# Hybrid decoder layer: B's projection units one tile further ahead, with three buffers for B's Q

## What was changed

B's units for tiles 0 and 1 stand in the last A stage, from step 2 on, and those of tile T+2 in tile T (T < 6). The pieces that bring the rotated rows move with them. B's Q has three buffers, the new one at byte 24576 of the arena, where cache keys of the sample lay before; its waits follow. The semaphore of the rotated rows is split in two, and the first cos/sin tables of B are loaded at the start of stage (3, 0) and not in the last one.

```diff
--- before.py
+++ after.py
@@ -181,9 +181,12 @@
                 for k, T, at in where:
                     unit(base + at, k, j + 1, T, 0)
             else:
-                for k, x, at in (("RBQ", 0, 12), ("BK", 0, 13), ("BV", 0, 14), ("BQ", 0, 15), ("BKT", 0, 16), ("BQ", 1, 17), ("BQ", 2, 18)):
-                    unit(base + at, k, x, 0, 0)
-                piece(base + 19, "qrot", 0)
+                for k, x, T, at in (("RBQ", 0, 0, 2), ("BQ", 0, 0, 4), ("BQ", 1, 0, 5), ("BQ", 2, 0, 6), ("RBQ", 0, 1, 7), ("BQ", 0, 1, 9), ("BQ", 1, 1, 10),
+                                    ("BQ", 2, 1, 11), ("BK", 0, 0, 12), ("BV", 0, 0, 13), ("BKT", 0, 0, 14), ("BK", 0, 1, 16), ("BV", 0, 1, 17),
+                                    ("BKT", 0, 1, 18)):
+                    unit(base + at, k, x, T, 0)
+                piece(base + 9, "qrot", 0)
+                piece(base + 14, "qrot", 1)
             if (j, H) == (2, 1):
                 piece(base + 2, "q3", 0)
             if (j, H) == (3, 0):
@@ -194,11 +197,11 @@
         for i in range(4):
             add_set(_tile_groups(T, 1), kind="B", j=i, T=T, H=T // 4)
             gates.append((len(steps) - 1, ("BG", i, T, 0)))
-        if T < 7:
-            for at, u in ((0, ("RBQ", 0, T + 1, 0)), (0, ("BQ", 0, T + 1, 0)), (1, ("BQ", 1, T + 1, 0)), (2, ("BQ", 2, T + 1, 0)),
-                          (3, ("BK", 0, T + 1, 0)), (4, ("BKT", 0, T + 1, 0)), (5, ("BV", 0, T + 1, 0))):
+        if T < 6:
+            for at, u in ((0, ("RBQ", 0, T + 2, 0)), (0, ("BQ", 0, T + 2, 0)), (1, ("BQ", 1, T + 2, 0)), (2, ("BQ", 2, T + 2, 0)),
+                          (3, ("BK", 0, T + 2, 0)), (4, ("BKT", 0, T + 2, 0)), (5, ("BV", 0, T + 2, 0))):
                 fill.setdefault(base + at, []).append(u)
-            piece(base + 3, "qrot", T + 1)
+            piece(base + 3, "qrot", T + 2)
         if T:
             for n, at in enumerate((2, 3, 4, 4, 5, 6, 6, 7)):
                 fill.setdefault(base + at, []).append(("O", 0, T - 1, n))
@@ -354,7 +357,7 @@
     spq = [place(30720 + 1024 * i, [128, 512], BF16) for i in range(2)]
     rbB = place(144928, [128, 512], F32)
 
-    QTB = place(32768, [128, 2, 4, 512], BF16)
+    QTB = [place(o, [128, 4, 512], BF16) for o in (32768, 24576, 36864)]
     KTB = place(40960, [128, 4, 512], BF16)
     V1B = place(49152, [128, 16, 128], BF16)
     vst = [place(57344 + 1024 * i, [128, 512], BF16) for i in range(2)]
@@ -461,7 +464,7 @@
     m_mi = [tally("mix_tile_in%d" % i, 16) for i in range(2)]
     m_rst = [tally("rope_rows_out%d" % i, 16) for i in range(2)]
     m_rq = [tally("q_rope_rows_in%d" % i, 32) for i in range(2)]
-    m_rqb = tally("b_q_rope_rows_in", 64)
+    m_rqb = [tally("b_q_rope_rows_in%d" % i, 64) for i in range(2)]
     m_rows0 = [tally("first_rows_in%d" % t, 64) for t in range(4)]
     m_v0 = [tally("first_v1_in%d" % t, 16) for t in range(4)]
     m_vst = tally("v_rows_out", 16)
@@ -623,7 +626,7 @@
             m_rq[n].add((3, n, "rot"))
             m_rq[n].add((3, n))
         if kind == "qrot":
-            m_rqb.add(n)
+            m_rqb[n % 2].add(n)
         if kind == "rope":
             for o in range(2 if n == "B" else 1 if n < 3 else 0):
                 m_sd.add((w, "rot%d" % o))
@@ -734,7 +737,7 @@
     def q_block(st, h, q, n):
         rows = slice(64 * h, 64 * h + 64)
         if st["kind"] == "B":
-            return by_query(QTB[rows, st["T"] % 2, st["j"], :], 1, q, n)
+            return by_query(QTB[st["T"] % 3][rows, st["j"], :], 1, q, n)
         if st["d"] == 16:
             return QT[rows, st["H"] * 2048:(st["H"] + 1) * 2048].rearrange("p (t r m q) -> p r q t m", t=4, r=4, m=32)[:, st["r"], q]
         return by_query(QT[rows, st["T"] * 512:(st["T"] + 1) * 512], st["d"], q, n)
@@ -904,7 +907,7 @@
         if st["kind"] == "B":
             if ("rows", "B", st["T"]) not in seen:
                 seen.add(("rows", "B", st["T"]))
-                e.wait_ge(m_rqb.sem, m_rqb.at[st["T"]])
+                e.wait_ge(m_rqb[st["T"] % 2].sem, m_rqb[st["T"] % 2].at[st["T"]])
                 e.wait_ge(m_ea.sem, m_ea.at[("BKT", 0, st["T"], 0)])
         elif st["kind"] == "acc":
             if ("rows", "acc", st["T"]) not in seen:
@@ -1063,13 +1066,15 @@
                 c, n = ((0, 512), (512, 256), (768, 512))[j]
                 e.copy(out=hsB[0:NS, c:c + n], in_=bank[0:NS, 0:n]).then_inc(m_ea.sem, 1)
         elif kind == "BQ":
-            if T >= 2:
-                e.wait_ge(m_sc.sem, m_sc.at[last_step[("B", T - 2)]])
+            if T >= 3:
+                e.wait_ge(m_sc.sem, m_sc.at[last_step[("B", T - 3)]])
+            elif T == 2:
+                e.wait_ge(m_sc.sem, m_sc.at[last_step[(False, 3, 1)]])
             elif T == 1:
-                e.wait_ge(m_sc.sem, m_sc.at[last_step[(False, 3, 1)]])
+                e.wait_ge(m_un.sem, m_un.at[LASTSP])
             else:
                 e.wait_ge(m_sc.sem, m_sc.at[last_step[(False, 3, 0)]])
-            e.copy(out=QTB[:, T % 2, j, :], in_=bank[:, :]).then_inc(m_ea.sem, 1)
+            e.copy(out=QTB[T % 3][:, j, :], in_=bank[:, :]).then_inc(m_ea.sem, 1)
         elif kind == "BKT":
             if T >= 4:
                 e.wait_ge(m_sc.sem, m_sc.at[last_step[("B", T - 3)]])
@@ -1613,8 +1618,8 @@
             e.wait_ge(m_ea.sem, m_ea.at[u])
             for h in range(2):
                 for c in range(3):
-                    e.dma_start(out=QTB[64 * h + 16 + 16 * c:64 * h + 32 + 16 * c, T % 2, 3, :],
-                                in_=QTB[64 * h:64 * h + 16, T % 2, c, :]).then_inc(m_qsp.sem, 16)
+                    e.dma_start(out=QTB[T % 3][64 * h + 16 + 16 * c:64 * h + 32 + 16 * c, 3, :],
+                                in_=QTB[T % 3][64 * h:64 * h + 16, c, :]).then_inc(m_qsp.sem, 16)
         elif kind in ("K", "BK"):
             n = KU.index(u)
             if n + 2 < len(KU):
@@ -1682,7 +1687,7 @@
             for h in range(2):
                 for x in range(2):
                     src = t_rotb[n].rearrange("(x h i f) t -> x h f i t", x=2, h=2, i=4)[x, h]
-                    e.dma_start(out=QTB[64 * h + 8 * x:64 * h + 8 * x + 8, n % 2, :, :], in_=src).then_inc(m_rqb.sem, 16)
+                    e.dma_start(out=QTB[n % 3][64 * h + 8 * x:64 * h + 8 * x + 8, :, :], in_=src).then_inc(m_rqb[n % 2].sem, 16)
         elif kind == "rope":
             e.wait_ge(m_sd.sem, m_sd.at[(w, 5)])
             if n == "B":
@@ -1762,8 +1767,8 @@
         for u in LEAD:
             sp_unit(e, u)
         for i in range(NV):
-            if i == last_step[("A", 3, 4, 1)] + 1:
-                e.wait_ge(m_pv.sem, m_pv.at[i - 1])
+            if i == STEP0[(3, 0)]:
+                e.wait_ge(m_ed.sem, m_ed.at[(("RQ", 0, 7, 0), 2)])
                 for t in range(2):
                     e.dma_start(out=cs[t].rearrange("p x f -> p (x f)"), in_=dc["CS"][t]).then_inc(m_csb[t].sem, 16)
             st = ended(i - 3)
```

## The program it belongs to

```python
parts = []
for _, d in ((128, 1), (512, 4), (2048, 16)):          # mixer A, 8 heads of 64
    m, den, o = _band_partial(_dilate(qa, d), _dilate(ka, d), _dilate(va, d))
    parts.append((_undilate(m, b, s, d), _undilate(den, b, s, d), _undilate(o, b, s, d)))
oa = _merge(parts)                                     # weighted by the softmax denominators
m, den, o = _band_partial(qb, kb, vb)                  # mixer B, 8 query and 2 KV heads, window 128
ob = _merge([(m, den, o)], sink)                       # with a learned sink for each head
mix = jnp.concatenate([oa * jax.nn.silu(ga), ob * jax.nn.silu(gb)], axis=-1)
y = _layer_norm(ALPHA * x + jnp.einsum('bse,ed->bsd', mix, w_o), ln_g, ln_b)
```

## Where the time went without the edit

| | |
|---|---|
| median of three runs | 1015.38 us (1014.04 to 1015.38) |
| the profiled execution | 1019.75 us |
| its span on the slowest core | 1018.1 us (cores: 998.4 to 1018.1) |
| TensorE matmuls busy | 807.9 us, 79% |
| VectorE busy | 625.4 us, 61% |
| ScalarE busy | 607.2 us, 60% |
| DMA moved | 131.25 MB, 129 GB/s |

### Profiler output for the unedited kernel

How to read it: one execution, slowest core, us unless ns; L and a number is a source line. 1 busy time by engine, 2 the same in 40 slices (tenths; PEclk the granted TensorE clock), 3 DMA queues, 4 the chain that set the end, 5 groups by cost and what they waited for, 6 DMA issues and landing times.

```text
span 1018.1 us, 24993 instructions; the slowest of 8 cores (998.4 to 1018.1 us)
## 1 busy us (share of the span) xinstructions
PE 807.9 (79%) x8695; PEld 477.3 (47%) x8788; DVE 625.4 (61%) x1282; ACT 607.2 (60%) x989; POOL 50.9 (5%) x78
## 2 busy tenths in 40 slices
PE   2769679769779779688788879698999878788765
PEld 1546436536546537456465544254444433334322
DVE  0224355766575756576856555358765787777786
ACT  1437257647557657367676867467666546565662
POOL 1000000111010101000000000000000000000000
PEclk9879789979889979899989899799999899999888
DMA  9968833767674676755354326326443655542443
GB/s 157 168 133 188 173 87 73 115 138 124 150 140 86 118 140 120 198 96 111 79 142 116 89 64 176 103 71 177 134 157 94 184 135 146 153 125 81 145 139 133
DMA packets 139510, 131.25 MB, mean 129 GB/s; under 512 B 63244, under 2 KB 119836, under 8 KB 137468
## 3 DMA queue, kind: packets, MB, share of 16 engines
q1 hardware_dynamic: 108764, 104.78, 36.7%
q0 software_dynamic: 30624, 24.88, 18.2%
HBM read 115.74 MB, written 37.83 MB: 151 GB/s over the span
## 4 chain that ended last, share of the span: by engine, by line
PE 47%; DMA 14%; DVE 13%; issue 12%; ACT 9%; SPq 3%; DVEq 1%; ACTq 0%; POOL 0%; POOLq 0%
PE ps L886 16%; PE ps L898 10%; PE ps L893 7%; PE scores L922 4%; PE ps L956 4%; DMA t_v<-arena 4%; PE ps L970 3%; ACT arena L1103 2%; DMA arena<-ca 2%; DMA arena<-arena 2%; DMA arena<-wA 2%; DMA pkva<-arena 2%; DVE arena L1497 1%; DVE arena L1410 1%; DMA arena<-c_CS 1%
## 5 line engine op out<-in xcount | busy, mean ns | idle before, releaser
L886 PE MATMUL ps<-xT_sb,arena 128*128 128x512 bf16 x959 | 254.5, 414 | 61.2 <-DMA xT_sb<-xT 22.4
L1103 ACT ACTIVATE arena<-scores 128x1024 bf16<-128x1024 f32 (+1 forms) x236 | 237.5, 1017 | 54.6 <-PE scores L922 53.3
L1410 DVE TENSOR_TENSOR arena<-arena 128x1024 bf16<-128x1024 bf16 (+1 forms) x236 | 160.1, 683 | 97.2 <-ACT arena L1103 95.8
L886 PEld LDWEIGHTS ps<-xT_sb,arena 128*128 128x128 bf16 x1024 | 99.6, 104 | 180.3 <-issue 96.1
L898 PE MATMUL ps<-arena,xT_sb 128*128 128x128 bf16 x2560 | 165.2, 225 | 9.4 <-DMA arena<-wA 3.1
L898 PEld LDWEIGHTS ps<-arena,xT_sb 128*128 128x128 bf16 x2560 | 152.8, 101 | 22.0 <-issue 19.9
L893 PE MATMUL ps<-arena 128*128 128x512 bf16 x484 | 116.1, 388 | 28.3 <-DVE arena L1469 12.5
L922 PE MATMUL scores<-arena 64*128 64x128 bf16 (+1 forms) x1616 | 109.9, 252 | 35.2 <-DMA arena<-t_rotb 14.8
L956 PE MATMUL ps<-arena 128*64 128x128 bf16 (+1 forms) x1616 | 101.1, 242 | 18.9 <-DVE arena L1410 12.8
L1092 ACT COPY arena<-ps 128x512 f32<-128x512 f32 x64 | 37.6, 588 | 130.0 <-PE ps L886 123.5
L970 PE MATMUL ps<-arena 128*64 128x256 bf16 (+2 forms) x904 | 95.8, 288 | 5.9 <-DVE arena L1427 2.8
(11 more groups left out here) (144 smaller groups left out, 821.8 us busy)
## 6 DMA issues: line engine op xcount, KB each, us to landing
arena<-ca SPq DMA_DIRECT2D x48, 256.0 KB, 6.0
arena<-x SPq DMA_DIRECT2D x21, 512.0 KB, 5.0
y<-arena SPq DMA_DIRECT2D x21, 512.0 KB, 3.0
arena<-c_CS SPq DMA_DIRECT2D x16, 512.0 KB, 5.5
xT_sb<-xT POOLq DMA_DIRECT2D x8, 1024.0 KB, 11.1
pkva<-arena SPq DMA_DIRECT2D x32, 256.0 KB, 4.4
arena<-t_v SPq DMA_DIRECT2D x15, 512.0 KB, 5.4
arena<-ca POOLq DMA_DIRECT2D x48, 128.0 KB, 6.6
```

The lines of the kernel that those rows point to most:

```text
L886: mm = e.matmul(bank[:, :], lhsT=w[:, kc, c:c + 128], rhs=rhs, start=(kc == 0), stop=(kc == 7))
L1103: e.activation(out=pT[i % 3][:, :, lo:], in_=scores[i % 2][:, :, lo:], func=AF.Exp, scale=0.125).then_inc(m_ex.sem, 1)
L1410: e.tensor_tensor(out=p, in0=p, in1=m, op=ALU.mult).then_inc(m_mk.sem, 1)
```

## On the chip

Run time went down by 1.4%.

The kernel after takes 1002.05 us (median of 4 runs, 1000.05 to 1006.80) beside 1015.38 us before (1014.04 to 1019.02); the ratio is 0.9863, 95% interval 0.9830 to 0.9897, or 10 to 17 us less. The ratios and their intervals are taken from the fast executions alone and are not exactly the quotients of the medians. The profiled execution took 1002.6 us, with a span of 1001.1 us on its slowest core (988 to 1001 us over the cores).

The account below looks back on a forecast made before the run. The prediction took TensorE's waits for rotated Q rows ahead of B's tiles 0 and 1 to lie on the path that sets the end. It summed 1015.4 - 14.8 - 2 + 6.5 - 5 = 1000.1 us, predicting 1000 us (994 to 1008).

Parts of the forecast that it names:

- Waits for rotated rows: TensorE's stops ahead of B's tiles 0 (5.6 us) and 1 (9.2 us), claimed on the critical path; 14.8 us given back.
- slowed matmuls behind them: Matmuls behind each wait for Q rows take about half as long again as their likes; another 2 us or so back.
- Growth of the last A stage: Last A stage takes one tile's units, 11 us of TensorE and 5 us of ScalarE copies; estimated 6.5 us longer.
- Copies and banks: In the last A stage, added copies go onto ScalarE, the fullest engine, and banks must wait; part of 6.5 us growth.
- Tile 6: Without 11 us of matmuls, tile 6 is bound by VectorE and the layer norm chain; gains perhaps 5 us.
- The waits turning into others: Ahead of tiles 0 and 1, waits become ones for output weights and mixed rows; part of 1019 us case, slower 0.05.
- The sum: Whole kernel: 1015.4 - 14.8 - 2 + 6.5 - 5 = 1000.1 us.

## Looking back

### Why the prediction came out right, and where its sum was off

The forecast was 1000 us (994 to 1008); the kernel took 1002.05 us. The main cause of the gain is that TensorE no longer stands still for data that go to DRAM and back. With the units where the change puts them and only the DMAs of the rotated Q rows issued late again, both waits were back (17.4 us on core 0, where they were 14.8 us before) and the kernel took 1026.21 us beside 1017.42 us of the kernel before; 17.7 us hang on the rows' timing, in a kernel whose two waits are 17.5 us in the mean of the cores and not 14.9 as before.

- **Waits for rotated rows, forecast 14.8 us, and 2 us for slowed matmuls behind them: right in kind, a little too large.** The wait ahead of tile 1 counts in full. It was 9.2 us on the slowest core and 9.9 us in the mean of the cores. Taken down to 2.2 us in the mean without moving a unit, by issuing the bulk loads behind the rows, it made tile 0 8.0 us shorter and gave a ratio of 0.9916. The wait ahead of tile 0, 5.6 us on the slowest core and 4.9 us in the mean, counts for most of its length: the last two steps of the A stage and the first two of tile 0 together became 4.1 us shorter, and 3.4 us shorter with tile 0's Q units alone made early. It does not count in full, since ScalarE and VectorE are behind there as well: after the change TensorE waits 1.05 us for a mask and 1.12 us for an exponential at this place. With tile 0's Q units alone early the time stayed the same within its interval (ratio 0.9995, 0.9971 to 1.0018), for these units cost about 1 us more at their new place. In all 14.7 us came back of the 16.8 us forecast: 12.2 us in tiles 0 and 1 and 2.5 us in the A stage's last two steps.
- **Growth of the last A stage, forecast 6.5 us: too small.** This is the term that was mis-sized most. The first 22 of the stage's 24 steps took 56.5 us and not 47.2, 9.3 us more; less the 2.5 us at its end, the stage took 60.6 us and not 53.8. The forecast let the gaps in the stage take 4.5 of the 11 us of added matmuls, and they took 1.7 us. Copies and banks hold the stage up in part, as the forecast named them, but that isn't settled: with 12.7 us of its matmuls taken out again and every copy kept, the stage shortened by just 4.0 us, TensorE waiting up to 2.45 us for a mask and 1.8 us for a bank, while its granted clock in the stage's first 12 steps was 0.70 to 0.79 over the cores, where it had been 0.94 to 1.00, and that made the matmuls that stayed longer.
- **Tile 6, forecast 5 us less: the number came out by luck.** Tile 6 went from 54.3 to 47.4 us, 6.9 us less. Tile 5, which the forecast left out, went from 53.6 to 55.5 us; it now holds the last tile's K and V with their output, which is the likely reason but was not tried. Together they are 5.0 us shorter, for 11 us of matmuls that leave tile 6. As forecast, VectorE is then the fullest engine there, busy 36.3 us of tile 6's 47.5 us on the slowest core.
- **The waits turning into others: didn't happen, but was near.** With Q two tiles ahead and K and V only one, TensorE waited 4.1 to 7.4 us for V's trip through DRAM on seven of eight cores and the time was that of before (ratio 0.9986, 0.9954 to 1.0017). The forecast looked at the rows of Q alone; it holds because the change takes V ahead as well.

The sum said 15.3 us. From the last A stage on the traces show 11.0 us as a mean over the cores, which is 14.7 - 9.3 + 5.0 + 0.6 (the last spread over the other tiles), and the timed runs 13.3 us (10 to 17). Ahead of the last A stage another 0.9 us are gone in the traces; the rest between 11.0 and 13.3 us lies within the interval and is not explained.

What makes the rows late is traffic, in part at least, for the queue's order was tried only together with it. In B's tile 0 the output weights (2 MB) and six loads of 512 KB (a cos/sin table, the layer norm vectors, x) run beside six copies of 16 KB. The copies took 9.0 us to land, where tile 0's took 1.8 us. With the weights held back until the copies were there, the copies took 5.67 us and the next hop 12.55 us, and the kernel became slower (ratio 1.0055, 1.0030 to 1.0080). The Trainium skill, page "DMA: Bandwidth & Descriptors", section "Queues, rings and completion order", says that each DMA engine takes turns between queues, a packet at a time. The trace agrees only in part: the rows did land at 628.35 us, ahead of the weights (issued at 615.24 us, 16.9 us to land), but by some 4 us only. The load of the mixed rows, 512 KB, stood ahead of them in their own queue and landed in 5.2 us, so the weights are not their only neighbour.

The Trainium skill, page "Perfetto Trace Analysis", section "Optimization Strategy" under "Identifying Performance Opportunities", advises interleaving stretches that have different contended engines. Here one tile's work left tile 6, where TensorE and VectorE were the fullest (41.5 and 39.9 of 54.0 us), for the first half of the last A stage, where TensorE and ScalarE were (18.1 and 17.8 of 21.3 us): the traces show 5.0 us back in tiles 5 and 6 and 9.3 us paid in the A stage. With the rows late the move left the part from the last A stage on 6.7 us longer than before, 2.6 us of it longer waits for rows. So no run shows a gain of it; TensorE was full in both places, so this is no clean case of the advice.

### What to carry to other kernels

A wait for a DMA at a seam is worth its full length only if the other engines are not behind there too; look at what waits come right after it (here 4.1 of 4.9 us came back). To price it, delay or advance the DMAs alone and leave the units in place: where the units move with it, their new place has a price of its own, which here hid a part of a gain of 3.4 us. Count work that is added to a stage whose engines are nearly full almost in whole: here 11 us of matmuls cost 9.3 us. When work is taken one tile further ahead, take every operand ahead that makes a trip through DRAM, since the longest trip hides the next. If small latency-bound DMAs share a stretch with bulk loads, first try to issue the bulk loads behind them: here the order of a few DMAs, with no unit moved, gave a ratio of 0.9916, some 60% of what the change gave (0.9863).

### What the runs showed of the hardware that was not expected

- TensorE's granted clock in the first 12 steps of the last A stage went up when wide matmuls were put in and down when they were left out: 0.76 to 0.91 over the cores before, 0.94 to 1.00 with eight wide units put in, and 0.70 to 0.79 with seven eighths of their matmuls left out. Part of what the units cost so came back. Of the two levels, 1.2 and 2.4 GHz, the lower (granted clock 0.51 from 558.8 to 559.9 us of the kernel before) made a group of eight products with V take 0.64 us where the higher (1.00 from 560.4 to 561.1 us) made it 0.41 us.
- A small DMA beside a 2 MB load took several times as long: the four reads of rotated rows, 32 KB each, landed 12.55 us after the last issue, and 1.97 us with no such load beside them, in the same execution. A load of 512 KB was in their own queue as well, issued 1 us ahead of the first of the four.
